# The second unit of gathers starts with 36 value blocks, and all picks of the second tile move into it

## The chip, the cores and the metric

The kernel runs on one core of one Trainium2 chip. The time is device microseconds of one execution; before the change it was 2441.34 us, the median of 3 runs (2440.86 to 2442.72). All data are float32.

## The reference, cut to what matters

One inference step of a trunk with two layers, for a prompt of 256 tokens and 8 x 8 sample tokens that share the weights. Layer 0 is a Mamba-2 mixer, layer 1 dilated attention over a shared K/V. After each mixer comes a PEER block, whose work fills most of the time: for each token 8 heads pick 16 experts out of 16384, and the rows of two tables are gathered.

```python
def block(xb):                                   # per token block, d_model 1024
    q = (xb @ w_query).reshape(blk, 8, 2, 128)
    s = jnp.einsum('thcd,ckd->thck', q, sub_keys)            # 128 scores twice
    top_s, top_i = lax.top_k(s, 16)
    cand = top_s[:, :, 0, :, None] + top_s[:, :, 1, None, :]
    best_s, best_j = lax.top_k(cand.reshape(blk, 8, 256), 16)
    idx = jnp.take_along_axis(cand_idx..., best_j, axis=-1)  # the picks
    gate = jax.nn.softmax(best_s, axis=-1)
    ue, ve = expert_u[idx], expert_v[idx]                    # 128 rows of 1024 each per token
    act = jax.nn.gelu(jnp.einsum('td,thkd->thk', xb, ue))
    return jnp.einsum('thk,thkd->td', gate * act, ve)
```

h = h + peer(rmsnorm(h)) is followed by a gated per-layer embedding, and in between the layers by the K/V projection.

## The kernel before, in words

The 320 tokens are three tiles: 0 and 1 with 128 prompt tokens each, 2 with 64 sample tokens. The program has a front part (norm, input projection, convolution, scan, until about 485 us) and then seven phases that are paced by gathers. A unit is one layer and one tile, (0,0), (0,1), (0,2), (1,0), (1,1), (1,2), and has 128, 128, 64, 128, 128, 64 blocks of two kinds:

- a key block ("u"): POOL gathers 128 rows of `peer_u`, one per token of the tile, for one of the picks; DVE multiplies them with the token's u and sums (`dot`, L2137; the vector u lies in PSUM, copied there by `show_u`, L2160);
- a value block ("v"): POOL gathers the 128 rows of `peer_v` of one token, and PE adds them, weighted by the token's coefficients, into sum banks (`combine`, L1072). The coefficients are made by DVE after the unit's last dot (`gelu`, L2147 to L2153), turned by PE, and laid out by ACT in batches of 16 (`place_batch`).

Phase ph gathers the keys of unit ph and the values of unit ph-1. `phase_blocks(ph)` writes the order by hand: with LEAD 6 it begins with key blocks, then mixes both kinds in proportion, and ends with the last values. All blocks go through one ring of 14 row slots: POOL (L2491) waits until the slot's former block is used (`slot_free`), and, at every 32nd key block, until the picks of the next quad are there (`expert`).

Beside the blocks each engine runs side work as a generator that is advanced by `due(ph, i)` steps after block i: SIDE_STEPS[ph] steps spread evenly over the phase's blocks. All engines walk the same list of blocks, but each waits only for what it uses: DVE passes a value block without waiting, PE a key block. Side work in phase 0 is `late()` (output projection, norm and queries of tiles 1 and 2) with the rest of the picks of tile 0, then the first 12 steps of `select(0, 1)`; in phase 1 the rest of it and `select(0, 2)`; in phases 2, 3 and 4 `chain(0..2)` (embedding, K/V, queries, attention, output, queries and scores of layer 1) with the picks of the tile before; in 5 and 6 the last embeddings. A quad of picks (`pick_quad`: two heads) is five steps on DVE: two top-16 searches of the halves, one of the candidates, two that turn positions into expert numbers; `finish_select` normalises the gates and turns the row numbers. `select` opens with two steps in which PE makes scores and ACT takes them, empty on DVE.

Weights come on SP's queue through a ring of four 1 MB slots; SP loads the next when PE has used one. At the end of phases 1 to 5 DVE copies the closed sums into h (`take_peer`) and then the next u.

Of the kernel before, what the change touches and what calls it, by code (L numbers as in the profile page):

```python
# [131 lines left out]
def build(nc, I, O, counts):  # L132
# [3 lines left out]
    with ctx:  # L136
# [179 lines left out]
        UNITS = ((0, 0), (0, 1), (0, 2), (1, 0), (1, 1), (1, 2))  # L316
        BLOCKS = (128, 128, 64)
        PSLOTS = 14
        LEAD = 6
        COLS = 32  # L320
        BATCH = 16
        HPT = (8, 8, 4)
# [1 line left out]
        def phase_blocks(ph):  # L324

            nu = BLOCKS[UNITS[ph][1]] if ph < 6 else 0
            nv = BLOCKS[UNITS[ph - 1][1]] if ph > 0 else 0
            i = j = 0
            while i < nu or j < nv:
                if j == nv or (i < nu and (i - LEAD) * nv <= j * nu):  # L330
                    yield "u", ph, i
                    i += 1
                else:
                    yield "v", ph - 1, j
                    j += 1
# [40 lines left out]
        def select_steps(t, first=0):  # L376
            return 5 * (HPT[t] // 2 - first) + 2 + (2 if first == 0 else 0)

        LATE_STEPS = 10 + 5 + 9
        EARLY_PICKS = 2 + 5 * 2  # L380

        SIDE_STEPS = (LATE_STEPS + EARLY_PICKS, select_steps(1) - EARLY_PICKS + select_steps(2), chain_steps(0), chain_steps(1), chain_steps(2), 11, 11)
        SEL = 11328
        sc = area(SEL, 2, 4, 128)
        top_v = area(SEL + 1024, 4, 16)
# [139 lines left out]
        PHASE_LEN = [sum(1 for _ in phase_blocks(ph)) for ph in range(7)]  # L525

        def due(ph, i):

            upto = lambda k: SIDE_STEPS[ph] * k // PHASE_LEN[ph]
            return upto(i + 1) - upto(i)  # L530

        def beside_half(a, b):
# [19 lines left out]
        def _(pe):  # L552
# [572 lines left out]
                    pe.wait_ge(*freed(("late_q", b)))  # L1125
                yield

            second_select = select(0, 1)

            def first_select():  # L1130
                for _ in range(8):
                    yield
# [2 lines left out]
            def beside(ph):  # L1135
                if ph == 0:
                    yield from both(late(), first_select())
                    for _ in range(EARLY_PICKS):
                        next(second_select)
                        yield  # L1140
                elif ph == 1:
                    yield from second_select
                    yield from select(0, 2)
                elif ph == 2:
                    yield from chain(0)
                elif ph < 5:
                    yield from beside_half(chain(ph - 2), ask_rest(ph - 3))
                else:
                    yield from embed(1, ph - 5)
# [211 lines left out]
        def _(act):  # L1361
# [372 lines left out]
                            freeing(act.activation(qTS[:, b, :], bank[:, 128:192], ACT.Copy), ("late_q", b))  # L1734
                    yield

            second_select = select(0, 1)

            def first_select():
                for _ in range(8):  # L1740
                    yield
# [2 lines left out]
            def beside(ph):  # L1744
                if ph == 0:
                    yield from both(late(), first_select())
                    for _ in range(EARLY_PICKS):
                        next(second_select)
                        yield
                elif ph == 1:  # L1750
                    yield from second_select
                    yield from select(0, 2)
                elif ph == 2:
                    yield from chain(0)
                elif ph < 5:
                    yield from beside_half(chain(ph - 2), ask_rest(ph - 3))
                else:
                    yield from embed(1, ph - 5)
# [33 lines left out]
        def _(dve):  # L1792
# [560 lines left out]
                for _ in range(4 + 9):  # L2353
                    yield

            second_select = select(0, 1)

            def first_select():
                yield from early_picks
                yield from finish_select(0, 0)  # L2360
# [1 line left out]
            def beside(ph):  # L2362
                if ph == 0:
                    yield from both(late(), first_select())
                    for _ in range(EARLY_PICKS):
                        next(second_select)
                        yield
                elif ph == 1:
                    yield from second_select
                    yield from select(0, 2)  # L2370
                elif ph == 2:
                    yield from chain(0)
# [177 lines left out]
```

How the kernel before makes its waits and increments, by code:

```python
        def claim(pe, key):  # L178
            b = turn[0] % ring[0]
            turn[0] += 1
            bank_uses[b] += 1
            jobs[key] = b, bank_uses[b]
            if bank_uses[b] > 1:
                pe.wait_ge(bank_free[b].sem, bank_uses[b] - 1)
            return banks[:, b, :]
# [8 lines left out]
        def filled(eng, key):  # L194
            eng.wait_ge(*full_at(key))
            return banks[:, jobs.get(key, (0, 1))[0], :]
# [58 lines left out]
        def weight(pe, key, user):  # L255
            i = load_index[key]
            last_user[i] = user
            pe.wait_ge(w_ready[i % NW].sem, 16 * (i // NW + 1))
            return slot_view(i)
# [4 lines left out]
        def load_weights(sp, upto):  # L264
            while load_sent[0] < upto:
                i = load_sent[0]
                if i >= NW:
                    user = last_user[i - NW]
                    if user is not None and user[0] == "read":
                        sp.wait_ge(*part_read.at(user))
                    else:
                        sp.wait_ge(*full_at(user))
                sp.dma_start(slot_view(i), loads[i][0]).then_inc(*w_ready[i % NW].mark(by=16))
                load_sent[0] += 1
# [216 lines left out]
            def s(ins, sig=None, key=None):  # L491
                sig = sig or order
                ins.then_inc(*sig.mark(key))
                eng.wait_ge(sig.sem, sig.n)
# [1 line left out]
            def freeing(ins, key):  # L496
                ins.then_inc(*free(key))
                eng.wait_ge(*freed(key))
# [1353 lines left out]
            def conv(b):  # L1852
                dve.wait_ge(*freed(("xbc", b)))
                if b >= 3:
```

## Time and profile before

| | |
|---|---|
| median of 3 runs | 2441.34 us |
| profiled execution, span (the only time it has) | 2443.1 us |
| PE busy | 1741.4 us (71%) |
| DVE busy | 1569.0 us (64%) |
| POOL busy | 1340.1 us (55%) |
| ACT busy | 260.7 us (11%) |
| DMA packets | 859.09 MB, mean 352 GB/s |

The 40 slices of the page, 61 us each, show the stages. The last three lines are the granted TensorE clock in tenths of full speed, the DMA's busy share in tenths, and the rate. The front part takes the first eight slices; from the ninth on the DMA is at nine tenths or more, with a dip in the twelfth.

```profile
PEclk9999899596756666689889887787877978699999
DMA  4332257399979999999999999999999999999997
GB/s 162 111 131 70 94 181 257 119 407 417 417 268 407 420 420 419 420 409 416 416 419 416 413 415 364 419 416 417 416 414 420 408 415 386 396 419 420 419 419 294
```

### The profile page before, as it was taken

The numbers are of one execution on the slowest core, as the hardware profiler recorded it, in microseconds if no ns is written. First come the engines' busy times: TensorE is split into PE (matmuls) and PEld (weight loads), VectorE is DVE, ScalarE is ACT, GpSimd is POOL, SyncE is SP. The second block draws the span as 40 slices with busy tenths as digits, with TensorE's granted clock in tenths as the row PEclk, the third lists the DMA queues.
The fourth block names the chain that finished last, engine by engine and source line by source line (L and its number), as shares of the span: only waits on it lengthen the run. The fifth ranks groups of instructions, "written<-read, shape, count | busy, mean of one in ns | idle before, by whom it ended". The sixth has DMA issues, their size and how long they took to land.

```text
span 2443.1 us, 22858 instructions
## 1 busy us (share of the span) xinstructions
PE 1741.4 (71%) x7437; PEld 762.4 (31%) x7437; DVE 1569.0 (64%) x3812; ACT 260.7 (11%) x628; POOL 1340.1 (55%) x1496
## 2 busy tenths in 40 slices
PE   7999799494406666678788676886756767556678
PEld 4577658334400010022335223451213412001112
DVE  2388777999798757652644898878765644733321
ACT  2133212001000000011110111110011100000000
POOL 0011653266547777755665556665645664677774
PEclk9999899596756666689889887787877978699999
DMA  4332257399979999999999999999999999999997
GB/s 162 111 131 70 94 181 257 119 407 417 417 268 407 420 420 419 420 409 416 416 419 416 413 415 364 419 416 417 416 414 420 408 415 386 396 419 420 419 419 294
DMA packets 270247, 859.09 MB, mean 352 GB/s; under 512 B 26288, under 2 KB 31344, under 8 KB 270128
## 3 DMA queue, kind: packets, MB, share of 16 engines
q0 software_dynamic: 184320, 671.17, 67.9%
q1 hardware_dynamic: 85808, 186.46, 20.3%
q8 instruction: 60, 0.98, 0.2%
q14 instruction: 59, 0.48, 0.1%
HBM read 845.26 MB, written 12.17 MB: 351 GB/s over the span
## 4 chain that ended last, share of the span: by engine, by line
POOL 23%; DMA 18%; PE 11%; issue 9%; DVE 8%; ACT 0%; SPq 0%; POOLq 0%; DVEq 0%; ACTq 0%
POOL arena L2491 23%; DMA arena<-peer_v,arena 11%; PE banks L880 4%; DVE arena L2137 3%; PE banks L1072 3%; DMA wring<-w_q 2%; DMA arena<-peer_u,arena 2%; DMA wring<-ple_w_gate 1%; DMA wring<-peer_w_query 1%; PE banks L820 1%; DMA wring<-w_o 1%; PE banks L989 1%; DVE arena L1951 1%; PE banks L558 1%; DVE arena L1948 1%
## 5 line engine op out<-in xcount | busy, mean ns | idle before, releaser
L2137 DVE SCALAR_TENSOR_TENSOR arena<-arena,banks 128x1024 f32<-128x1024 f32 x640 | 763.1, 1219 | 451.5 <-DMA arena<-peer_u,arena 445.1
L1072 PE MATMUL banks<-arena 128*32 128x512 f32 x2560 | 703.5, 726 | 383.3 <-DMA arena<-peer_v,arena 376.9
L2491 POOL DMA_INDIRECT arena<-peer_u,arena x640 | 606.2, 947 | 386.2 <-issue 186.4
L2491 POOL DMA_INDIRECT arena<-peer_v,arena x640 | 607.4, 949 | 351.1 <-issue 173.4
L1072 PEld LDWEIGHTS banks<-arena 128*32 128x32 f32 x2560 | 93.7, 117 | 870.3 <-DMA arena<-peer_v,arena 704.9
L880 PE MATMUL banks<-wring,uT 128*128 128x512 f32 (+3 forms) x448 | 217.5, 634 | 40.7 <-DMA wring<-w_q 17.8
L558 PE MATMUL banks<-cst,arena 128*128 128x128 f32 (+2 forms) x349 | 61.3, 330 | 147.3 <-DVE arena L2153 82.2
L634 PE MATMUL banks<-uT,wring 128*128 128x320 f32 x512 | 139.1, 433 | 0.0
L880 PEld LDWEIGHTS banks<-wring,uT 128*128 128x128 f32 (+1 forms) x448 | 78.0, 184 | 188.2 <-issue 153.5
L2424 POOL COPY arena<-arena 128x3 f32<-128x3 f32 x32 | 6.0, 188 | 207.5 <-ACT arena L1416 207.5
L634 PEld LDWEIGHTS banks<-uT,wring 128*128 128x128 f32 x512 | 96.7, 190 | 39.8 <-issue 0.4
L558 PEld LDWEIGHTS banks<-cst,arena 128*128 128x128 f32 (+2 forms) x349 | 47.5, 171 | 196.3 <-DVE arena L2153 82.4
L820 PE MATMUL banks<-uT,wring 128*128 128x128 f32 x512 | 70.5, 297 | 8.6 <-issue 8.6
L820 PEld LDWEIGHTS banks<-uT,wring 128*128 128x128 f32 x512 | 65.2, 207 | 33.9 <-issue 33.9
L602 PE MATMUL banks<-wring,uT 128*128 128x512 f32 (+1 forms) x256 | 73.8, 501 | 0.0
L558 PE MATMUL banks<-cst,u 128*128 128x128 f32 (+1 forms) x164 | 29.5, 348 | 58.9 <-DVE u L1818 55.9
L1948 DVE MAX8 arena<-arena 128x8 f32<-128x128 f32 (+1 forms) x208 | 60.7, 333 | 13.7 <-ACT arena L1449 12.7
L1951 DVE FIND_INDEX8 arena<-arena 128x8 uint32<-128x128 f32 (+1 forms) x208 | 67.4, 336 | 0.0
L1100 PE MATMUL banks<-wring,uT 128*64 128x512 f32 (+1 forms) x128 | 60.2, 623 | 3.2 <-DVE uT L1923 3.2
L2188 DVE TENSOR_SCALAR arena<-arena 128x512 f32<-128x512 f32 (+1 forms) x10 | 4.5, 455 | 87.9 <-ACT arena L1565 87.8
L1120 PE MATMUL banks<-uT,wring 128*128 128x192 f32 x256 | 46.5, 347 | 11.5 <-issue 10.5
L2137 DVE DVE_READ_ACCUMULATOR arena<-arena,banks 128x1 f32 x640 | 52.5, 82 | 0.0
(270 smaller groups left out, 1883.2 us busy)
## 6 DMA issues: line engine op xcount, KB each, us to landing
wring<-peer_w_query SPq DMA_DIRECT2D x40, 1024.0 KB, 18.4
wring<-ssm_w_in SPq DMA_DIRECT2D x24, 1024.0 KB, 7.2
wring<-w_q SPq DMA_DIRECT2D x18, 1024.0 KB, 20.4
wring<-ssm_w_out SPq DMA_DIRECT2D x16, 1024.0 KB, 9.1
wring<-ple_w_gate SPq DMA_DIRECT2D x12, 1024.0 KB, 12.2
arena<-peer_u,arena POOLq DMA_INDIRECT x640, 11.6
arena<-peer_v,arena POOLq DMA_INDIRECT x640, 9.9
out_sample_ssm<-arena SPq DMA_DIRECT2D x16, 512.0 KB, 3.8
```

The source lines that it names most:

```text
L558: mm = pe.transpose(bank[0:c, col:col + r], src, ident[0:r, 0:r])
L602: mm = pe.matmul(out, uT[:, kk, OFF[t]:OFF[t] + ROWS[t]], cols, start=(kk == 0), stop=(kk == KD - 1))
L634: mm = pe.matmul(acc[:, 0:NTOK], w[k // 4][:, k % 4, j * 128:(j + 1) * 128], uT[:, k, :], start=(k == 0), stop=(k == KD - 1))
L820: mm = pe.matmul(bank[:, 0:R], w[k // 4][:, k % 4, (b % 4) * 128:(b % 4 + 1) * 128], uT[:, k, OFF[t]:OFF[t] + R], start=(k == 0), stop=(k ...
L880: mm = pe.matmul(bank[0:ROWS[t], 0:w.shape[2]], uT[:, kk, OFF[t]:OFF[t] + ROWS[t]], w[:, k, :], start=(kk == 0), stop=(kk == kchunks - 1))
L1072: mm = pe.matmul(sums(t, at, half), place_of(t, at), rows_buf[:, k, half * 512:(half + 1) * 512], start=at < spots(t), stop=False, skip_gr ...
L1100: mm = pe.matmul(acc[t][0:ROWS[t], :], uT[:, kk, OFF[t]:OFF[t] + ROWS[t]], w[:, k, :], start=(kk == 0), stop=(kk == 15))
L1120: mm = pe.matmul(bank[:, 0:192], w[k // 4][:, k % 4, (b % 4) * 128:(b % 4 + 1) * 128], uT[:, k, 128:320], start=(k == 0), stop=(k == KD - 1))
L1948: step(j, dve.max(out_v[:, o], values))
L1951: step(j, dve.max_index(out_i[:, o], out_v[:, o], values))
L2137: dve.scalar_tensor_tensor(rows_buf[:, k, :], rows_buf[:, k, :], 1.0, u_now, ALU.mult, ALU.mult, accum_out=pact[:, n % 2, at:at + 1]).then ...
L2491: pool.indirect_dma_start(rows_buf[:, k, :], None, tables[kind], bass.IndirectOffsetOnAxis(ap=rows, axis=0))\
```

## The change

Three edits in numbers and one in the generators. LEAD becomes a value for each phase, -36 for phase 1: a key block may only come when 36 value blocks are behind. So phase 1 is 36 value blocks, 92 pairs, and 36 key blocks. The early steps of `select(0, 1)` go from phase 0 to the start of phase 1, and SIDE_STEPS becomes 24 and 38 for the first two phases (36 and 26 before). SPREAD is new: the steps are spread over the first 104, 152, 192, 192, 192, 192, 64 blocks of a phase, or its length if that is less. The phases have 128, 256, 192, 192, 256, 192 and 64 blocks, so this shortens the spread in phases 0, 1 and 4.

```diff
-        LEAD = 6
+        LEAD = (6, -36, 6, 6, 6, 6, 6)
@@ phase_blocks
+            ahead = LEAD[ph]
-                if j == nv or (i < nu and (i - LEAD) * nv <= j * nu):
+                if j == nv or (i < nu and (i - ahead) * nv <= j * nu):
@@
         LATE_STEPS = 10 + 5 + 9
-        EARLY_PICKS = 2 + 5 * 2
-        SIDE_STEPS = (LATE_STEPS + EARLY_PICKS, select_steps(1) - EARLY_PICKS + select_steps(2), chain_steps(0), chain_steps(1), chain_steps(2), 11, 11)
+        SIDE_STEPS = (LATE_STEPS, select_steps(1) + select_steps(2), chain_steps(0), chain_steps(1), chain_steps(2), 11, 11)
+        SPREAD = (104, 152, 192, 192, 192, 192, 64)
@@ due
-            upto = lambda k: SIDE_STEPS[ph] * k // PHASE_LEN[ph]
+            upto = lambda k: min(SIDE_STEPS[ph], SIDE_STEPS[ph] * k // min(SPREAD[ph], PHASE_LEN[ph]))
@@ beside, on PE, ACT and DVE alike
-            second_select = select(0, 1)
                 if ph == 0:
                     yield from both(late(), first_select())
-                    for _ in range(EARLY_PICKS):
-                        next(second_select)
-                        yield
                 elif ph == 1:
-                    yield from second_select
+                    yield from select(0, 1)
                     yield from select(0, 2)
```

POOL, from its last work for the scan (L2470, after it L2456) into the gathers. Before:

```order
L2470 TENSOR_TENSOR arena<-arena,small 128x1024 x2
L2491 DMA arena<-peer_u,arena 128x1024 x135
L2491 DMA arena<-peer_v,arena 128x1024
L2491 DMA arena<-peer_u,arena 128x1024
L2491 DMA arena<-peer_v,arena 128x1024
L2491 DMA arena<-peer_u,arena 128x1024
```

After:

```order
L2456 TENSOR_TENSOR arena<-arena,small 128x1024 x2
L2477 DMA arena<-peer_u,arena 128x1024 x128
L2477 DMA arena<-peer_v,arena 128x1024 x36
L2477 DMA arena<-peer_u,arena 128x1024
L2477 DMA arena<-peer_v,arena 128x1024
L2477 DMA arena<-peer_u,arena 128x1024
```

The 128 key gathers of unit 0 were followed by 7 of unit 1; now 36 value gathers of unit 0 stand between.

DVE, at the seam of phases 0 and 1 (TENSOR_TENSOR to SCALAR_TENSOR_TENSOR of 128x128 is the end of the GELU, 128x512 and 128x32 are steps of a quad of picks, the COPY is the next u). Before:

```order
L2150 TENSOR_SCALAR arena<-arena 128x128
L2151 TENSOR_TENSOR arena<-arena 128x128
L2153 SCALAR_TENSOR_TENSOR arena<-arena 128x128
L1982 TENSOR_TENSOR arena<-arena,cst 128x512
L1985 TENSOR_TENSOR arena<-arena 128x512
L1986 TENSOR_REDUCE arena<-arena 128x32
L1989 SCALAR_TENSOR_TENSOR arena<-arena 128x32
L1990 TENSOR_SCALAR arena<-arena 128x32
L1993 TENSOR_TENSOR arena<-arena 128x32
L2160 COPY banks<-u 128x1024
L2137 SCALAR_TENSOR_TENSOR arena<-arena,banks 128x1024 x8
```

After:

```order
L2128 SCALAR_TENSOR_TENSOR arena<-arena,banks 128x1024 x76
L2138 TENSOR_TENSOR arena<-arena 128x128
L2139 TENSOR_SCALAR arena<-arena 128x128
L2140 TENSOR_TENSOR arena<-arena 128x128
L2141 TENSOR_SCALAR arena<-arena 128x128
L2142 TENSOR_TENSOR arena<-arena 128x128
L2144 SCALAR_TENSOR_TENSOR arena<-arena 128x128
L2151 COPY banks<-u 128x1024
L1939 MAX arena<-arena 128x8 x2
L1942 MAX_INDEX arena<-arena 128x8 x2
L1946 MATCH_REPLACE arena<-arena 128x128 x2
```

Before, the tenth step of the picks stood right after the GELU and the other nine between the dots of unit 0. Now 76 dots follow each other, and the first pick stands behind the copy of u.

DVE, at the seam of phases 4 and 5 (64-wide rows close the picks of unit (1,2); three COPYs are `take_peer`). Before:

```order
L2102 TENSOR_REDUCE small<-arena 128x4
L2103 RECIPROCAL small<-small 128x4
L2104 TENSOR_TENSOR arena<-arena,small 128x64
L2092 TENSOR_SCALAR arena<-banks 64x64
L2093 TENSOR_SCALAR arena<-banks 64x64
L1797 COPY small<-cst 128x1
L2165 COPY h<-banks 128x512
L2166 COPY h<-banks 64x512
L2167 COPY h<-banks 64x512
L2160 COPY banks<-u 128x1024
```

After:

```order
L2083 TENSOR_SCALAR arena<-banks 64x64
L2084 TENSOR_SCALAR arena<-banks 64x64
L1788 COPY small<-cst 128x1
L2128 SCALAR_TENSOR_TENSOR arena<-arena,banks 128x1024 x29
L2138 TENSOR_TENSOR arena<-arena 128x128
L2139 TENSOR_SCALAR arena<-arena 128x128
L2140 TENSOR_TENSOR arena<-arena 128x128
L2141 TENSOR_SCALAR arena<-arena 128x128
L2142 TENSOR_TENSOR arena<-arena 128x128
L2144 SCALAR_TENSOR_TENSOR arena<-arena 128x128
```

The picks ended after the phase's last dot; now 29 dots of the phase stand behind them.

## Rows read from the trace of the kernel before

**Rows 1.** Page, part 3: DMA queues with packets, MB, share of 16 engines.

```profile
q0 software_dynamic: 184320, 671.17, 67.9%
```

**Rows 2.** Windows (engines' busy us with instructions, PEclk, DMA share, GB/s), around 700 us.

```profile
560.00:580.00 20.00, 3.01 (x16) 2.49 (x16) 19.07 (x46) 3.99 (x8) 8.72 (x10) 0.50 1.03 415
680.00:700.00 20.00, 0.00 (x0) 0.00 (x0) 19.66 (x50) 0.60 (x1) 8.96 (x10) 0.50 0.82 282
700.00:720.00 20.00, 0.00 (x0) 0.00 (x0) 19.62 (x57) 0.00 (x0) 8.36 (x10) 0.50 0.77 265
720.00:740.00 20.00, 7.61 (x31) 2.69 (x33) 19.43 (x50) 1.65 (x5) 10.14 (x12) 0.59 0.65 214
740.00:1020.00 280.00, 185.84 (x481) 23.03 (x479) 196.27 (x470) 3.15 (x10) 211.67 (x225) 0.67 1.03 419
```

**Rows 3.** Waits, 656 to 730 us: who for whom, us in total, times, longest.

```profile
PE banks L558 <- DVE arena L2153: 82.2, 1, 82.2
POOL arena L2491 <- DVE arena L2137: 31.4, 17, 5.0
```

**Rows 4.** Timeline of POOL: start us, us, operation, idle before and releaser.

```profile
742.23 0.94 POOL L2491 DMA_INDIRECT arena<-peer_u,arena  x1 [0.30 <-issue]
743.47 0.93 POOL L2491 DMA_INDIRECT arena<-peer_v,arena  x1 [0.31 <-issue]
```

**Rows 5.** Timeline of DVE, dots without side work.

```profile
591.08 1.22 DVE L2137 SCALAR_TENSOR_TENSOR arena<-arena,banks 128x1024 f32<-128x1024 f32 x1
592.22 1.22 DVE L2137 SCALAR_TENSOR_TENSOR arena<-arena,banks 128x1024 f32<-128x1024 f32 x1
```

**Rows 6.** Timeline of DVE, first pick step of quads 0 and 1.

```profile
656.24 0.48 DVE L1948 MAX8 arena<-arena 128x8 f32<-128x128 f32 x2
...
692.52 0.48 DVE L1948 MAX8 arena<-arena 128x8 f32<-128x128 f32 x2
```

**Rows 7.** Windows of line L2137 alone: DVE busy with dots in that stretch.

```profile
656.24:692.50 36.26, 20.97 (x37) 0.50 0.96 379
```

**Rows 8.** Timeline of DVE, PE and ACT after unit 0's last dot.

```profile
721.65 0.29 DVE L2147 TENSOR_TENSOR arena<-arena 128x128 f32<-128x128 f32 x1
726.31 1.23 DVE L2160 COPY banks<-u 128x1024 f32<-128x1024 f32 x1
...
724.67 1.94 PE L1072 MATMUL banks<-arena 128*32 128x512 f32 x8 [0.69 <-ACT arena L1716]
726.53 2.08 PE L713 MATMUL banks<-arena 128*128 128x128 f32 x8
...
728.69 0.60 ACT L1449 ACTIVATE arena<-banks 128x512 f32<-128x512 f32 x1 [3.82 <-PE banks L713]
```

**Rows 9.** Windows of 10 us in which the rate falls, phases 3 to 5.

```profile
1480.00:1490.00 10.00, 0.00 (x0) 0.00 (x0) 9.45 (x21) 0.00 (x0) 5.14 (x5) 0.50 0.73 276
1490.00:1500.00 10.00, 4.84 (x23) 3.26 (x23) 9.76 (x20) 2.28 (x4) 4.86 (x6) 0.50 0.79 250
2050.00:2060.00 10.00, 10.00 (x53) 3.75 (x51) 2.44 (x16) 1.95 (x4) 1.61 (x2) 0.84 0.71 278
2110.00:2120.00 10.00, 6.52 (x24) 1.03 (x24) 9.90 (x16) 1.38 (x3) 4.64 (x5) 0.73 0.90 331
2120.00:2130.00 10.00, 6.10 (x20) 0.86 (x18) 5.38 (x11) 0.38 (x1) 7.53 (x9) 0.75 0.98 365
```

**Rows 10.** Line L2491 from 780 to 1000 us: idle before it, and landing.

```profile
  issue: 53.7, 176
...
DMA to landing us min/median/max: 7.0/7.6/8.2
```

**Rows 11.** Windows of phase 3, its first third, and phase 4.

```profile
1344.00:1459.00 115.00, 76.85 (x225) 28.84 (x223) 106.49 (x311) 13.14 (x26) 61.85 (x66) 0.84 1.03 414
1344.00:1663.00 319.00, 230.02 (x947) 117.36 (x947) 266.07 (x651) 43.33 (x92) 185.77 (x195) 0.80 1.01 406
1663.00:2099.00 436.00, 300.50 (x1251) 101.08 (x1243) 285.30 (x734) 43.97 (x100) 239.58 (x252) 0.79 1.02 411
```

More of the change, by code:

```diff
@@ L1735, in late @@
                     yield
-            second_select = select(0, 1)
             def first_select():
@@ L1746, in beside @@
                     yield from both(late(), first_select())
-                    for _ in range(EARLY_PICKS):
-                        next(second_select)
-                        yield
                 elif ph == 1:
-                    yield from second_select
+                    yield from select(0, 1)
                     yield from select(0, 2)
@@ L2354, in late @@
                     yield
-            second_select = select(0, 1)
             def first_select():
@@ L2364, in beside @@
                     yield from both(late(), first_select())
-                    for _ in range(EARLY_PICKS):
-                        next(second_select)
-                        yield
                 elif ph == 1:
-                    yield from second_select
+                    yield from select(0, 1)
                     yield from select(0, 2)
```

## The prediction, as it was made before the change was run

> **What bounds the kernel now.** I read the queues first: all 1280 gathers, 128 rows of 4 KB each, take 67.9% of the time of the 16 DMA engines [rows 1]. Then I cut the span into windows. From 740 to 1020 us the DMA share is 1.03 and the rate 419 GB/s: one gather is 128 x 4096 bytes = 524 KB, so 1.25 us of that rate. POOL issues one gather in 0.94 us and starts the next 1.24 us after the last [rows 4], so two things of the same pace stand behind each other, and any time in which POOL or the DMA stands idle is lost for good. From 500 us on the run is a transfer of a fixed number of bytes, and the question is only where the rate falls under 419.
>
> It falls at the seam of the first two units: 282, 265 and 214 GB/s in three windows of 20 us [rows 2]. In these DVE is busy 19.4 to 19.7 of 20 us, and PE does nothing before 720. The waits say the same: POOL stood 31.4 us in 17 pieces for a dot product (L2137) to free a row slot, and PE 82.2 us for the coefficients of unit 0 (L2153) [rows 3]. DVE is the bound there because it does two things at once: the last dots of unit 0 and the first two quads of picks of unit 1. Smaller holes: 276 and 250 GB/s from 1480 to 1500 in phase 3, 278 from 2050 to 2060, and 331 and 365 from 2110 to 2130 at the seam of phases 4 and 5 [rows 9].
>
> **The change part by part.** No operation is added or removed; bytes, gathers, dots and picks stay as many. Three things move.
>
> (a) The seam of phases 0 and 1. The 12 early steps (2 empty, 10 of picks) leave phase 0. One quad of picks runs from 656.24 to 692.52, 36.3 us [rows 6], of which dots take 20.97 [rows 7], so it costs DVE 15.3 to 15.7 us; I take 15.6, and two quads are 31. Dots alone start 1.14 us apart [rows 5], less than the 1.25 us in which the DMA delivers one, so without the picks DVE keeps up and phase 0 ends at the DMA's pace. POOL goes on with 36 value gathers of unit 0, for which the row numbers are ready, so nothing holds the DMA. The loss that goes is that of the three windows: 20 us x (419-282 + 419-265 + 419-214)/419 = 6.5 + 7.4 + 9.8 = 23.7 us.
>
> What is late next there? The value blocks need the coefficients. After the last dot the GELU starts (721.65); PE's first combines come at 724.67 and take 1.94 us for two blocks at half clock, so 0.97 us each, under 1.25; then PE makes the scores in 2.08 us and ACT takes the first at 728.69 [rows 8]. So the first slot comes free some 4 us after the last dot, while 13 slots ahead are issued, 13 x 1.25 = 16 us of transfers: covered. The next wait is POOL's on the experts of unit 1's first quad, before its first key gather. By the same rows the scores reach DVE about 8 us after the last dot, and a quad without dots is 15.6: 24 us. The gather that needs it stands 36 blocks = 45 us behind, less the 7.6 us that a gather takes from issue to landing [rows 10]: 37 us. Covered by 13 us.
>
> The picks of unit 1 now fall into 152 blocks. DVE does 9 of 38 steps in the 36 value blocks without waiting; the rest come at one step in 4 blocks. From there to the end of quad 3 are 13 steps with about 42 us of picks, beside 26 dots x 1.14 = 30: 72 us of DVE in 52 blocks = 65 us of DMA. DVE falls behind by 7 us. What it may fall behind: 14 slots x 1.24 = 17.4, less 7.6 for the landing and about 2.3 for the wait and the dot itself, is 7.5, and a little of the 7.6 is queue. So it is just covered; I price it at 0, bounds 0 to 7.
>
> The last 36 blocks of phase 1 are keys alone, 1.14 against 1.25 us. The coefficients of unit 1 now come only at the end, followed by the copy of the sums (three copies of half the size of u's, an estimate of 0.6 each) and u (1.23 us [rows 8]): DVE pauses for about 2 (GELU) + 1.9 + 1.2 = 5 us plus a dot. That again fits into the 7.5. Bounds 0 to 5, I take 0.
>
> In phase 0 the norm for tiles 1 and 2, for which PE's late queries wait, moves from the 42nd to the 52nd dot, 10 x 1.14 = 11 us later. At 560 to 580, where the norm stands now and DVE is full, the rate is 415, and PE is empty from 680 to 720 [rows 2], so its queries have 40 us of room. This costs 0; bounds 0 to 4.
>
> (b) Phase 4. SPREAD makes its 100 steps of chain(2) fit into the first 192 of 256 blocks, which the change's name doesn't say. Phase 4 takes 436 us with DVE busy 285 [rows 11]. Of the 285, 128 dots are 146, so 139 is side work, 134 without the seam's own. In the new first 192 blocks stand about 99 dots = 113, together 247 us. The DMA needs there 192 x 1.25 = 240 and the other loads, 436 - 256 x 1.25 = 116: 356 us. DVE is then busy 69%, where phase 3 has 266 of 319 = 83% [rows 11] and where a third with 106.5 of 115 still moves 414 GB/s. A step takes 356/100 = 3.6 us, in phase 3 319/86 = 3.7. So the density is one that the trace knows, and it knows a price: one hole of 10 x (419-276 + 419-250)/419 = 7.4 us in phase 3 [rows 9], where PE waits for a run of DVE steps. In return the last picks no longer lie on the seam to phase 5: 2110 to 2130 lost 2.1 + 1.3 = 3.4, which goes, as 64 blocks without side work stand between. The hole at 2050 to 2060 (3.4) comes with PE full and DVE empty: PE stands behind with its side work, in order, and the gathers restart after it; it moves with its steps and stays. I take -3.4 for the seam and +2 for new holes; bounds -7 (both holes go) and +7.
>
> (c) The steps within phases 2, 3, 5 and 6 stand as before: 0.
>
> Sum against the profiled execution: 2443.1 - 23.7 - 3.4 + 2 = 2418.0. The profiled span is 1.8 us above the median of the runs, 2441.3, so -25.1 gives 2416.2 there.
>
> **The rule that speaks against it.** POOL's issue takes 0.94 us and the gap behind it 0.30 [rows 4], with DVE 70% busy with dots and picks from 740 to 1020 [rows 2], and the gaps stay at that: 53.7 us in 176 of them, 0.31 each [rows 10]. By the Trainium skill, SBUF — State Buffer, "SBUF: two separate sides", a VectorE operation in a two-port mode locks GpSimd out so that it can't write the descriptors of its own DMAs, and the DMA starves. By that rule, picks that now run without a pause beside 36 gathers would slow them; by the rows they don't. The rival it gives is the fourth one below.
>
> **The rivals.**
> 1. Phase 4 gives back more: its chain at 1.92 blocks a step puts PE's in-order waits closer together, and two or three holes of the phase 3 kind open (7.4 us each), 15 to 20 us. For it: the hole at 2050 is of that kind, with PE full and POOL busy only 1.6 of 10 us [rows 9], and DVE and PE answer each other in most steps. Against: the same step time in phase 3 costs one. Time: 2441.3 - 23.7 - 3.4 + 13 = 2427. Chance 0.13.
> 2. The picks in phase 1 outrun the slots: the 7 us lag, plus a step that begins just as a row lands (3 us on average), goes past the 7.5. Loss 5 to 7, time 2422. It is within my range; chance 0.10.
> 3. Phase 4 gains all: the holes at 2050 and 2110 both go and none opens. Time 2441.3 - 23.7 - 7 = 2411. Chance 0.06.
> 4. The lock: two quads of picks are 31 us of DVE without a dot between; if POOL stands for half of that, 16 us are lost of the gain, 2432. Chance 0.02.
> 5. Slower. Phase 4 is bound by round trips and not by bytes: if a step can't go faster than the 4.4 us it takes now (436/100), 192 blocks take 440 us and the last 64 another 80, 520 against 436, so 84 - 25 = 59 us slower, 2500. It decides from a step time of about 3.9 us on (25 us more than 3.6 x 100). Phase 3's 3.7 speaks against it. Chance 0.02.
> 6. The change doesn't do what it says: POOL's list shows the 36 value gathers and DVE's list shows unit 0 ending on 76 dots without a pick, so this has no chance worth a number; a stall at the seam that only moves to the first key gather of unit 1 would need the picks to take 13 us longer than their rows. Time 2430, chance 0.01.
>
> **How the numbers follow.** My forecast has 0.66, rivals as given. The likeliest is 2416. Its own range is 2411 to 2422, by the bounds of (b) and a part of those in (a). To leave no more than 2 in 10 out, I take in rivals 2 and most of 3 and 1: 2408 to 2427. What a measurement of this kernel tells from no change is about 0.2%, 4.9 us; all but rival 5 are faster by more, as the costliest of the others ends at 2432. Faster 0.96, same 0.02, slower 0.02.
>
> **What would show it.** Right: 415 GB/s or more in every window from 500 us to the end of unit 1's picks; the last dot of unit 0 near 695 instead of 721; the first key gather of unit 1 issued around 732 without a wait on DVE; DVE idle for about 17 us before it; a gather of phase 2 lands 24 us earlier than now; after phase 4 no window under 400 at the seam. Wrong: POOL waiting on L2137 in the first 150 blocks of phase 1 (rival 2), POOL's issue over 1.24 beside picks (rival 4), windows under 400 in the first 192 blocks of phase 4 with PE idle or POOL waiting on L1072 (rivals 1 and 5).

## The result, and the profile after

The changed kernel takes 2430.56 us (median of 5 runs, 2429.15 to 2434.47) against 2441.34 of the kernel before beside it (also 5 runs, 2440.76 to 2449.61): a ratio of 0.9944, 95% interval 0.9927 to 0.9961. In a second comparison it was 0.9952 (0.9935 to 0.9970). It is 0.56% faster where the forecast had 1.0%; the time lies 3.6 us above the upper end of the range, 2427. The profiled execution has a span of 2432.7 us, 10.4 under the 2443.1 of before.

The slices of the page of after, of 61 us each (granted clock in tenths, DMA share in tenths, GB/s), answer to those shown of before:

```profile
PEclk9999899696777666589799787797878875799999
DMA  4331257399999999999999999999999999999997
GB/s 162 109 134 70 94 174 258 124 387 417 416 420 419 420 417 420 420 385 416 403 418 415 416 416 369 418 415 417 404 392 418 403 380 388 419 420 420 420 419 295
```

The 268 of the twelfth slice before is now 420. New are 385 and 403 in the 18th and 20th (seam of phases 1 and 2, and 1160 to 1180 us), and 404, 392, 403 and 380 from the 29th on (phase 4). Windows of after (columns as in [rows 2]):

```profile
680.00:700.00 20.00, 0.45 (x1) 0.18 (x1) 19.43 (x35) 0.31 (x1) 14.21 (x15) 0.50 1.03 420
700.00:720.00 20.00, 17.13 (x88) 4.67 (x88) 13.66 (x59) 2.17 (x6) 12.72 (x13) 0.88 1.03 418
720.00:740.00 20.00, 17.25 (x74) 3.27 (x72) 6.92 (x38) 0.83 (x2) 15.14 (x16) 1.00 1.03 420
...
1030.00:1040.00 10.00, 5.76 (x20) 2.18 (x24) 9.45 (x27) 1.20 (x2) 4.70 (x5) 0.50 0.89 347
1040.00:1050.00 10.00, 10.00 (x38) 3.24 (x31) 5.53 (x10) 0.00 (x0) 7.54 (x9) 0.87 0.92 303
...
1760.00:1770.00 10.00, 7.44 (x34) 1.98 (x37) 1.26 (x1) 1.53 (x3) 2.95 (x4) 1.00 0.70 229
...
1970.00:1980.00 10.00, 9.07 (x52) 3.71 (x49) 1.99 (x14) 2.19 (x5) 3.01 (x4) 1.00 0.70 281
1980.00:1990.00 10.00, 3.91 (x35) 1.49 (x32) 9.86 (x41) 0.60 (x1) 5.65 (x6) 0.91 0.90 325
2010.00:2020.00 10.00, 0.00 (x0) 0.00 (x0) 9.55 (x23) 0.00 (x0) 4.24 (x4) 0.50 0.92 361
2020.00:2030.00 10.00, 7.67 (x33) 1.63 (x33) 9.73 (x23) 0.49 (x2) 6.34 (x8) 0.67 0.90 313
...
2090.00:2100.00 10.00, 4.62 (x17) 0.92 (x15) 4.96 (x7) 1.89 (x5) 7.53 (x8) 0.87 1.02 419
```

The three windows of 282, 265 and 214 GB/s [rows 2] are at 418 to 420, and the seam of phases 4 and 5 is clean (419 against 331 and 365 [rows 9]). What was gained there is in part lost in the others. A window in which the rate is well under 419 GB/s is called a hole below, and what it costs is its length x (419 - rate)/419.

Since all 1280 gathers are of one size, the finest view is how far they have got. Each gather leaves 16 completion records in the trace (20480 for 1280). All these records are put in order of time; the time of record 16 x (n + 1) in the kernel before, less the same in another kernel, is the gain at gather n. The table gives it in us at five of them, less what it was at gather 0, since the front part, which no kernel here changes, starts the gathers up to 4 us apart from run to run. The last column is what phase 4 changes, gather 1088 less gather 768 (its first); a negative number is a loss against the kernel before.

The kernels are named by the first part of their names below; after_again is the changed kernel measured a second time, with f1, g1 and h1.

| kernel | median us, ratio (95%) | 160 | 384 | 416 | 768 | 1088 | phase 4 |
|---|---|---|---|---|---|---|---|
| after | 2430.56, 0.9944 (0.9927 to 0.9961) | 23.9 | 23.6 | 20.5 | 19.5 | 11.6 | -7.9 |
| after_again | 2433.41, 0.9952 (0.9935 to 0.9970) | 23.2 | 22.3 | 18.8 | 18.2 | 7.8 | -10.4 |
| e1 | 2423.82, 0.9918 (0.9897 to 0.9940) | 23.4 | 21.5 | 18.7 | 18.5 | 19.5 | +1.0 |
| e2 | 2451.52, 1.0025 (1.0010 to 1.0039) | -0.1 | -0.2 | -0.9 | -2.1 | -6.8 | -4.7 |
| e3 | 2427.38, 0.9933 (0.9913 to 0.9954) | 23.8 | 16.3 | 17.9 | 15.5 | 15.1 | -0.4 |
| e4 | 2424.71, 0.9922 (0.9904 to 0.9940) | 23.9 | 22.0 | 19.3 | 17.8 | 17.1 | -0.7 |
| f1 | 2423.89, 0.9913 (0.9897 to 0.9929) | 23.6 | 23.1 | 19.2 | 18.5 | 17.5 | -1.0 |
| g1 | 2446.85, 1.0009 (0.9997 to 1.0022) | 1.3 | 1.3 | -4.7 | -3.6 | -3.5 | +0.1 |
| h1 | 2452.57, 1.0031 (1.0018 to 1.0044) | 23.2 | 22.1 | 18.5 | 17.1 | -12.2 | -29.3 |
| s1 | 2429.59, 0.9944 (0.9931 to 0.9956) | 23.5 | 11.8 | 13.7 | 11.9 | 13.7 | +1.8 |
| s2 | 2441.12, 0.9991 (0.9978 to 1.0003) | 23.5 | 21.6 | 18.5 | 16.5 | 4.6 | -11.9 |
| s3 | 2428.51, 0.9942 (0.9929 to 0.9955) | 23.9 | 21.5 | 18.0 | 15.6 | 14.0 | -1.6 |
| s4 | 2423.22, 0.9917 (0.9904 to 0.9930) | 23.9 | 23.7 | 20.0 | 17.0 | 16.9 | -0.1 |
| k1 | 2424.07, 0.9918 (0.9902 to 0.9934) | 23.7 | 22.3 | 19.5 | 18.2 | 21.2 | +3.0 |
| k2 | 2429.58, 0.9938 (0.9923 to 0.9953) | 24.0 | 23.2 | 19.6 | 19.6 | 14.3 | -5.3 |

Each row is one profile, and this sets what a small difference is worth. after and after_again are one kernel and differ by 2.5 us in phase 4. The five kernels with 256 blocks and 14 slots that differ only before phase 4 (e1, e3, f1, s1, s4) lie between -1.0 and +1.8 there. The seven with the same phase 1 (both of after, e1, e4, h1, k1, k2) lie between 21.5 and 23.6 at gather 384.

For after the steps add up: 23.9 at the first seam, 0.3 lost in phase 1, 3.1 at the seam of phases 1 and 2, 1.0 in phases 2 and 3, 7.9 in phase 4, and 1.4 at the start: 10.2 of the 10.4.

### The profile page after: what moved, and what is told of

It is laid out like the page before. It is cut to its first block and busy times, and to the rows that moved or that the text cites. A ratio compares the mean times of both kernels' runs of the same rounds, so it can differ in the third digit from the quotient of the medians.

```text
span 2432.7 us, 22858 instructions
## 1 busy us (share of the span) xinstructions
PE 1714.0 (70%) x7437; PEld 762.8 (31%) x7437; DVE 1572.1 (65%) x3812; ACT 261.0 (11%) x628; POOL 1348.2 (55%) x1496
## 5 line engine op out<-in xcount | busy, mean ns | idle before, releaser
L1073 PE MATMUL banks<-arena 128*32 128x512 f32 x2560 | 673.1, 713 | 299.7 <-DMA arena<-peer_v,arena 294.6
L1073 PEld LDWEIGHTS banks<-arena 128*32 128x32 f32 x2560 | 91.8, 116 | 759.0 <-DMA arena<-peer_v,arena 589.7
L821 PE MATMUL banks<-uT,wring 128*128 128x128 f32 x512 | 69.1, 293 | 10.2 <-issue 10.2
L1121 PE MATMUL banks<-uT,wring 128*128 128x192 f32 x256 | 47.2, 350 | 11.5 <-issue 10.4
L559 PEld LDWEIGHTS banks<-cst,u 128*128 128x128 f32 (+1 forms) x164 | 24.3, 196 | 94.2 <-DVE u L1809 67.1
## 6 DMA issues: line engine op xcount, KB each, us to landing
wring<-peer_w_query SPq DMA_DIRECT2D x40, 1024.0 KB, 17.5
```

The costliest lines, as they stand in the source:

```text
L559: mm = pe.transpose(bank[0:c, col:col + r], src, ident[0:r, 0:r])
L821: mm = pe.matmul(bank[:, 0:R], w[k // 4][:, k % 4, (b % 4) * 128:(b % 4 + 1) * 128], uT[:, k, OFF[t]:OFF[t] + R], start=(k == 0), stop=(k ...
L1073: mm = pe.matmul(sums(t, at, half), place_of(t, at), rows_buf[:, k, half * 512:(half + 1) * 512], start=at < spots(t), stop=False, skip_gr ...
L1121: mm = pe.matmul(bank[:, 0:192], w[k // 4][:, k % 4, (b % 4) * 128:(b % 4 + 1) * 128], uT[:, k, 128:320], start=(k == 0), stop=(k == KD - 1))
```

## The experiments

**Which part of the change costs: phase 4.** e1_tile2_256 gives back its 256 blocks, e4 takes 224, h1 160 (the edit of e1; the other two differ in that number alone):

```diff
-        SPREAD = (104, 152, 192, 192, 192, 192, 64)
+        SPREAD = (104, 152, 192, 192, 256, 192, 64)
```

> The changed kernel with the side steps of phase 4 spread over all 256 blocks again (SPREAD[4] 192 to 256), all else as changed. In the changed kernel's trace, phase 4 (1680 to 2100 us) loses about 17 us of gather time in windows under 419 GB/s, against 9.6 in the kernel before; the lead at block 0 of phase 4 is 18 us and at its end 10. Theory A (the denser side steps of phase 4 cost these 8 us): about 2422.5 us, 8 below the changed kernel, the holes around 1970 and 2010 go, and the seam of phases 4 and 5 has its small hole (3.4 us) back. Rival B (phase 4 lost its lead because it was entered 18 us earlier and its other loads come at another time, not because of the density): 2430, unchanged. Rival C (the forecast before the run): the density gains 1.4 us, so 2432.

> The changed kernel with the side steps of phase 4 in 224 of 256 blocks. Theory A in its simple form (loss grows with density): halfway, about 2426.5. Theory A in its other form (loss comes from single steps that meet in-order waits, by chance of their place): off the line between 192 and 256 by more than 3 us to either side. Rival B: 2430.

> The changed kernel with the side steps of phase 4 in its first 160 blocks and not 192 (1.6 blocks a step). Measured from the block times: 256 lost nothing, 224 lost 0.5 us, 192 lost 8. Theory A (TensorE's in-order waits while value slots are held; once the blocks between two steps are fewer than what hides a step, the loss grows fast): 20 us or more against 256, 2445, ratio about 1.000. Rival B (192 met an unlucky place): loss as at 224 or 192, ratio 0.992 to 0.995.

e2_before_tile2_192 puts the denser spread alone into the kernel before:

```diff
-            upto = lambda k: SIDE_STEPS[ph] * k // PHASE_LEN[ph]
+            upto = lambda k: min(SIDE_STEPS[ph], SIDE_STEPS[ph] * k // min(192, PHASE_LEN[ph]))
```

> The kernel before with one part of the change alone: the side steps of each phase are squeezed into its first 192 blocks at most; phases 2, 3 and 5 have 192 blocks, 192 or fewer anyway, so phase 4 changes, and phase 1 (256 blocks, 26 steps) has its picks a third denser as well. Theory A: phase 4 costs 8 us more than before, 2449, and phase 1 changes nothing, as the DMA is full there. Rival B (phase 4 lost only by its earlier entry): 2441. Rival C (the forecast before the run): 2440.

Phase 4's change against before is +1.0 us with 256 blocks, -0.7 with 224, -7.9 and -10.4 with 192 (two profiles) and -29.3 with 160. Theory A holds, and not as a straight line: nearly nothing down to 2.2 blocks a step, then a steep fall. Rival B and the forecast's +1.4 fall. In e2 the phase loses 4.7 with the old entry, so that the density is enough to make a loss without the rest of the change; but the loss is less than the 8 expected, and whether the earlier entry adds the other 3 to 6 is open. Its other 2.1 are lost in phases 1 to 3, where kernels with one and the same code differ by as much. e1 is faster than before by 0.8% (0.9918) where the changed kernel has 0.9944 and 0.9952, though the intervals of e1 and the changed one touch; those of f1 (below) and after_again, measured together, don't, but f1 differs in phase 1 too.

**One place or a pace?** k1 makes only steps 1 to 50 of phase 4 dense, k2 only steps 51 to 100 (instead of the even spread; the rest of each line, for the other phases, is cut at the three dots):

```diff
+            upto = lambda k: (min(50, 50 * k // 96) + min(50, 50 * max(0, k - 96) // 160)) if ph == 4 else ...   # k1
+            upto = lambda k: (min(50, 50 * k // 128) + min(50, 50 * max(0, k - 128) // 96)) if ph == 4 else ...   # k2
```

> The changed kernel, with steps 1 to 50 of phase 4 in 96 blocks (as dense as in the change, 1.92 blocks a step) and steps 51 to 100 in the other 160 (3.2 a step). In the changed kernel the gather rate falls at 1760 to 1770 and 1795 (about step 29, TensorE's projections and combines, 5.3 us), 1885 to 1900 (step 68, 1.8), 1975 to 1985 (step 89, scores, 5.5) and 2015 to 2025 (step 98, picks, 3.9); with 256 blocks the last two are there too, with 4.1 and 2.5. Theory A (single places, where in-order waits of TensorE or a run of VectorE steps hold more blocks than the slots cover): the hole at step 29 stays, 4 to 6 us over e1_tile2_256, the late ones shrink under 4.1 and 2.5; the phase loses 3 to 6 us more than with 256. Rival B (a pace that the phase can't hold for long): the second half makes it good, within 1 us of 256.

> The changed kernel, with steps 1 to 50 of phase 4 in 128 blocks (2.56 a step, as without the change) and steps 51 to 100 in 96 (1.92 a step), so the side work ends at block 224 as in e4_tile2_224. Theory A: the hole at step 29 goes (under 1 us), those at steps 68, 89 and 98 are as in the changed kernel, 1.8, 5.5 and 3.9 us, less 2.5 for a seam without picks: the phase loses 3 to 5 us more than with 256; k1 and k2 together make the 8 to 10 of the changed kernel. Rival B: as e4_tile2_224, 0.5 us.

The window from 1760 to 1770 in e1, k1 and k2, with the seam of phases 4 and 5 in k1 and the place of the scores (step 89) in k2:

```profile
1760.00:1770.00 10.00, 6.61 (x21) 1.74 (x20) 5.99 (x14) 1.22 (x2) 5.55 (x6) 0.94 1.04 416
```

```profile
1760.00:1770.00 10.00, 7.60 (x37) 1.96 (x37) 2.47 (x3) 1.53 (x3) 4.27 (x5) 1.00 0.73 233
...
2090.00:2100.00 10.00, 6.65 (x24) 0.76 (x20) 9.96 (x18) 0.14 (x2) 6.48 (x7) 0.88 0.98 383
```

```profile
1760.00:1770.00 10.00, 6.59 (x22) 1.64 (x19) 5.86 (x14) 1.22 (x2) 4.69 (x5) 0.93 1.03 415
2010.00:2020.00 10.00, 7.95 (x68) 3.59 (x66) 7.87 (x38) 2.28 (x6) 5.08 (x6) 1.00 0.71 240
```

The hole at step 29 is there when its half is dense (233) and gone when it isn't (415, 416). In e1 and k2 that step itself comes some 12 us later, and their windows from 1770 to 1790 are at 419 and 422. The late holes follow their half. So the holes stand at single places of the side work. For the sum, k1 went as its rival B had it: 2424.07 us beside e1's 2423.82, and not the 3 to 6 more of theory A. Its phase gains 3.0, since at 3.2 blocks a step the late holes, which cost about 7 us in e1, shrink to between 1 and 2 (383 at the seam). k2 loses 6.3 against e1, where its rival B had 0.5 and theory A 3 to 5. The two halves together make 4.3 less than e1, and the changed kernel 9 to 11; the gap is larger than the scatter, so the holes also act on each other. What happens at step 29 of after, first TensorE's timeline:

```profile
1756.55 3.62 PE L881 MATMUL banks<-wring,uT 128*64 128x512 f32 x8 [0.93 <-DMA wring<-w_q]
1760.10 1.05 PE L1073 MATMUL banks<-arena 128*32 128x512 f32 x4
1763.71 3.65 PE L881 MATMUL banks<-wring,uT 128*64 128x512 f32 x8 [2.56 <-DMA wring<-w_q]
1767.29 1.91 PE L1073 MATMUL banks<-arena 128*32 128x512 f32 x12
```

GpSimd's timeline in the same stretch:

```profile
1755.90 0.94 POOL L2477 DMA_INDIRECT arena<-peer_v,arena  x1 [6.47 <-PE banks L1073]
1757.15 0.94 POOL L2477 DMA_INDIRECT arena<-peer_u,arena  x1 [0.31 <-issue]
1761.43 0.94 POOL L2477 DMA_INDIRECT arena<-peer_v,arena  x1 [3.34 <-PE banks L1073]
1762.67 0.94 POOL L2477 DMA_INDIRECT arena<-peer_u,arena  x1 [0.30 <-issue]
1768.62 0.94 POOL L2477 DMA_INDIRECT arena<-peer_v,arena  x1 [5.00 <-PE banks L1073]
```

TensorE takes one block (4 matmuls of L1073) between two projections of 3.6 us, and waits for the weights of each, in order. The value rows behind it keep their slots, and GpSimd issues two gathers in 5.5 and then 7.2 us. While weights flow the DMA is full all the same: the window from 1740 to 1760 is at 416 GB/s. From 1760 on the DMA records hold hardly any weights (7 GB/s of them in the first 5 us), those few gathers are all that is left, and the window is at 229. SyncE had its last weights issued by 1741 and issues the next load at 1767, after waiting 26.9 us for TensorE. The same happens in e1 12 us later: TensorE takes one block between projections of 5.3 and 3.7 us (1768 to 1779), GpSimd waits 4.2 and 3.2 us for it, SyncE waits 27.6 us, and the DMA stays at 419. So this order alone makes no hole. In e1 a gather issued from 1760 to 1770 takes some 18 us to land, in after 7 to 8: I take it that what is still queued in the DMA covers the place, and that the denser steps have used it up. This is read from the rows and from the number of blocks, and neither TensorE's order nor the queue was changed by itself.

**Do the slots cover it?** s2 is the changed kernel and s3 is e1, each with PSLOTS = 13 and not 14.

> The changed kernel with 13 row slots and not 14: 1.24 us less of gathers between an engine's pause and a waiting GpSimd. Theory A (in phase 4 TensorE and VectorE pause for their side steps in order, and only the slots cover it): phase 4's loss grows from 8 to 13 us or more, seams by 1 us each, together 10 us over the changed kernel: ratio 0.998 to 1.001. Rival B (phase 4 with 192 is bound by its other loads, or by an engine's work, and the slots don't matter there): within 3 us of the changed kernel, 0.9945 to 0.9965.

> e1_tile2_256 with 13 row slots and not 14, as the pair of s2_after_13_slots. Theory A: with 2.56 blocks a step the pauses of phase 4 are further apart than the slots need, so the loss there is 2 to 4 us, and with 1 us more at each seam it is 5 us above e1: ratio about 0.994. Rival B: as e1, 0.992. If it loses as much as s2 does against the changed kernel, the slots are a price of their own, with no bearing on the density.

By the table above s2 loses 3.2 us against after_again by gather 1088, 1.5 of them in phase 4; s3 loses 5.5 against e1, 2.6 in phase 4. By medians it is 0.39% and 0.24%. The slots don't tell the dense from the loose: theory A's 5 us more in s2's phase 4 did not come, and 1.5 and 2.6 are within the scatter of one profile. So these two runs don't show that the slots are what covers phase 4's steps.

**The first seam.** g1_values_first_only is the kernel before with the order of the blocks alone; the 10 steps of picks stay in phase 0:

```diff
-        LEAD = 6
+        LEAD = (6, -36, 6, 6, 6, 6, 6)
-                if j == nv or (i < nu and (i - LEAD) * nv <= j * nu):
+                if j == nv or (i < nu and (i - LEAD[ph]) * nv <= j * nu):
```

> The kernel before with one part of the change alone: phase 1 begins with 36 value blocks (and ends with 36 key blocks), while the 12 early steps with the picks of unit 1's first two quads stay in phase 0 and phase 4 keeps 256 blocks. Theory A (the forecast's: VectorE is the bound at the seam, since it does picks and the last dots of unit 0 at once): the 23.7 us of the three windows from 680 to 740 stay, nothing is gained there, and the keys-only end costs 3 at the seam of phases 1 and 2: 2441 to 2445, a ratio of 1.000 to 1.002. Rival B (GpSimd waits there for the row numbers of unit 1's keys, so values first are enough): the gain of 23 us comes without moving a pick, 2421, ratio 0.992.

```profile
680.00:700.00 20.00, 0.00 (x0) 0.00 (x0) 19.69 (x51) 0.60 (x1) 9.23 (x10) 0.50 0.79 279
700.00:720.00 20.00, 0.00 (x0) 0.00 (x0) 19.62 (x55) 0.00 (x0) 8.36 (x10) 0.50 0.78 265
720.00:740.00 20.00, 14.10 (x85) 3.88 (x85) 16.12 (x66) 1.89 (x6) 12.02 (x13) 0.79 0.74 258
```

The first two windows of g1 are those of before and the third is at 258 and not 214. Values first gain 1.3 us, so moving the picks out is what the gain needs, as the forecast said. (At the seam of phases 1 and 2 g1 loses 6.0, where 3 were expected.) The move of the picks alone can't be run, since the key gathers of unit 1 would then wait for picks that stand behind them.

**The seam of phases 1 and 2.** e3_values_last keeps the 36 leading values and mixes the rest to the end, with phase 4 in 256:

```diff
-        LEAD = (6, -36, 6, 6, 6, 6, 6)
+        LEAD = (6, 6, 6, 6, 6, 6, 6)
+        FIRST = (0, 36, 0, 0, 0, 0, 0)
-                if j == nv or (i < nu and (i - ahead) * nv <= j * nu):
+                if j == nv or (j >= first and i < nu and (i - ahead) * (nv - first) <= (j - first) * nu):
```

> As e1_tile2_256, and phase 1 still begins with 36 value blocks, but the other 92 value blocks and the 128 key blocks are mixed evenly, so that the phase ends with values and not with 36 key blocks alone. Theory D: at the seam of phases 1 and 2 VectorE does the GELU, the copy of the sums and of u and then the norm in a row, and all 14 slots wait for its dots; with values at the end TensorE frees slots meanwhile, so the 4.5 us lost there (350 and 299 GB/s around 1030 to 1050) go, and most of the 2.2 around 1170: 5 us below e1, about 2417.5. Rival E: these holes belong to the picks being finished late or to the norm and scores of phase 2 and stay wherever the keys stand: as e1, 2422.5. Rival F: fewer keys at the end means a denser mix of dots and picks in the middle of phase 1, where VectorE then falls behind: 5 us above e1, 2427.

The seam is clean, but 6 to 7 us are lost around 800 us. Both D and F seemed right, so f1 was made, e3 with FIRST[1] = 40 and SPREAD[1] = 208:

> All that the runs so far point to: phase 1 begins with 40 value blocks, the other 88 values are mixed evenly with the 128 keys to the end, the picks of phase 1 take 208 blocks and not 152, and phase 4 has its steps in 256. In e3_values_last the first mixture lost 7.4 us around 780 to 820, where VectorE is 97% busy. Theory D: per block it had 128/220 = 0.58 dots x 1.14 us = 0.66 and six quads x 15.6 us / 152 = 0.62 of picks, 1.28 us against the 1.25 of a gather; with 208 blocks it is 0.66 + 0.45 = 1.11, so nothing is lost in phase 1 and the seam of phases 1 and 2 stays at 419 GB/s: some 3 us below e1_tile2_256, ratio about 0.9905. Rival E: the loss in e3 is of single long pick steps and stays at 5 or more: ratio 0.993.

The window at 800 in e3 and in f1, and the seam in f1:

```profile
800.00:820.00 20.00, 6.76 (x19) 0.95 (x21) 19.41 (x47) 0.31 (x1) 12.99 (x14) 0.59 0.97 362
```

```profile
800.00:820.00 20.00, 11.16 (x26) 1.09 (x24) 19.42 (x48) 0.00 (x0) 15.12 (x17) 0.59 1.03 420
...
1030.00:1040.00 10.00, 6.55 (x28) 2.36 (x28) 9.44 (x27) 1.19 (x2) 4.80 (x6) 0.50 0.82 287
1040.00:1050.00 10.00, 10.00 (x34) 3.43 (x27) 4.15 (x8) 0.00 (x0) 7.56 (x9) 0.93 0.97 335
```

The sum of dots and picks per block was right: 1.28 us loses, 1.11 doesn't. But the seam in f1 loses 5.8 us with the same mixed end that lost 0.8 in e3. Theory D on the seam falls: not the kind of the last blocks decides. The time from issue to landing differs between the two, 11.6 us and 7.3. s1 is f1 with one wait in GpSimd's loop, and tests that:

```diff
+                    if use * PSLOTS + k == 320:
+                        pool.wait_ge(gathered[(k - 1) % PSLOTS].sem, 16 * ((319 // PSLOTS) + 1))
```

> As f1_mixed_208, and in phase 1 GpSimd lets its queue run empty once: before the 321st gather (about 930 us) it waits for the landing of the 320th. In f1 a gather takes 11.6 us from issue to landing at 950 to 1020 us and the seam of phases 1 and 2 loses 5.8 us; in e3_values_last, where VectorE's lag had emptied the queues around 800 us, it is 7.3 us and 0.8. The kernel before has 8.2 and 1.3. Theory S (the 16 DMA engines have drifted apart in the long full stretch, a row is complete only with its slowest engine, so its slot comes free later and the 14 slots cover less of VectorE's pause at the seam): the drain costs 5 to 8 us at 930, the landing time falls to 7 to 8.5 us behind it, and the seam loses under 2; by the end 1 to 4 us above f1. Rival T (landing time and the seam's loss have nothing to do with each other): the landing falls or not, the seam loses 5 to 6 again, and the end is 5 to 8 us above f1.

The last issue before the pause and the first behind it:

```profile
927.28 0.94 POOL L2480 DMA_INDIRECT arena<-peer_v,arena  x1 [0.30 <-issue]
940.36 0.94 POOL L2480 DMA_INDIRECT arena<-peer_u,arena  x1 [12.13 <-DMA arena<-peer_v,arena]
```

From issue to landing, 945 to 1010 us, in s1 and then in f1:

```profile
DMA to landing us min/median/max: 6.3/6.4/6.9
```

```profile
DMA to landing us min/median/max: 11.4/11.5/12.5
```

The seam of phases 1 and 2 in s1, where f1 had 287 and 335:

```profile
1030.00:1040.00 10.00, 3.52 (x11) 0.62 (x11) 9.63 (x19) 2.27 (x6) 7.51 (x8) 0.78 1.03 421
1040.00:1050.00 10.00, 6.49 (x26) 2.75 (x27) 8.87 (x22) 1.19 (x2) 7.32 (x8) 0.54 1.03 420
```

One empty queue costs 11 us, more than the 5 to 8 expected, and behind it the landing time is 6.4 and the same seam loses 0.5. For this order of blocks theory S holds and rival T falls: with an emptied queue alone the seam's loss goes. s4 is the counterpart with keys at the end, e1 with SPREAD[1] = 190:

> e1_tile2_256 with the picks of phase 1 in 190 blocks and not 152. e1 loses 1.7 us between blocks 224 and 288, at 97% of VectorE (407 GB/s from 800 to 820): 0.5 dots x 1.14 + 94/152 of picks = 1.19 us a block against 1.25. With 190 it is 0.57 + 0.49 = 1.06. Theory D: the 1.7 us come back, 1.7 below e1, ratio 0.991. Rival T: the landing time rises instead, as in f1, and the seam of phases 1 and 2 takes them back: as e1.

Phase 1 stands at 23.7 at gather 384 where e1 has 21.5, though kernels with e1's phase 1 reach 23.6 too, so that this is not clear of the scatter. The landing time rose to 12.4, above the 10.0 to 10.8 of those seven, and the seam then lost 5.9 where they lose 4.4 to 5.3. So the expectation's rival T came, and the net is that of e1. Among the seven themselves those that lost 0.3 to 0.9 us by gather 384 (both of after, k2) land in 10.6 to 10.8 us behind it, and those that lost 1.1 to 1.9 (e1, e4, h1, k1) in 10.0.

## Why the prediction was right and wrong, step by step

- **Bound, and the seam of phases 0 and 1: right.** 23.7 us were forecast, 23.9 and 23.2 measured. The last dot of unit 0, the first pick, DVE's wait for the first dot of unit 1, and the first key gather of unit 1:

```profile
696.12 1.22 DVE L2128 SCALAR_TENSOR_TENSOR arena<-arena,banks 128x1024 f32<-128x1024 f32 x1
...
706.42 0.49 DVE L1939 MAX8 arena<-arena 128x8 f32<-128x128 f32 x2 [5.93 <-ACT arena L1445]
...
743.00 1.22 DVE L2128 SCALAR_TENSOR_TENSOR arena<-arena,banks 128x1024 f32<-128x1024 f32 x1 [15.84 <-DMA arena<-peer_u,arena]
...
731.91 0.94 POOL L2477 DMA_INDIRECT arena<-peer_u,arena  x1 [0.30 <-issue]
```

  695 and 732 were forecast; the wait before the first dot of unit 1 is 15.8 us (forecast 17). The picks begin 10.3 us after the last dot and not 8, which the 13 us of cover take up.
- **The picks in 152 blocks, priced 0 with bounds 0 to 7: right.** Between gathers 160 and 384 after loses 0.3 us, after_again 0.9, e1 1.9. Rival 2's mechanism showed fully at 1.28 us a block (e3, 7.5 us) and only faintly at the 1.19 of the change: from 780 to 1000 us GpSimd waits 2.0 us, in 3 pieces, for a dot, and e1 has one window at 407 GB/s.
- **The end of phase 1, priced 0 with bounds 0 to 5: wrong in size, 3.1 us.** The pause was rightly listed and too short, and its cover too large:

```profile
1020.46 1.22 DVE L2128 SCALAR_TENSOR_TENSOR arena<-arena,banks 128x1024 f32<-128x1024 f32 x1
...
1022.11 0.29 DVE L2138 TENSOR_TENSOR arena<-arena 128x128 f32<-128x128 f32 x1 [0.43 <-DVE arena L2128]
...
1023.94 0.69 DVE L2156 COPY h<-banks 128x512 f32<-128x512 f32 x1
...
1027.37 1.22 DVE L2128 SCALAR_TENSOR_TENSOR arena<-arena,banks 128x1024 f32<-128x1024 f32 x1
...
1035.96 1.28 DVE L1809 SCALAR_TENSOR_TENSOR u<-h,small,gain 128x1024 f32<-128x1024 f32 x1
...
1028.87 0.95 POOL L2477 DMA_INDIRECT arena<-peer_v,arena  x1 [1.60 <-DVE arena L2128]
...
1038.78 0.94 POOL L2477 DMA_INDIRECT arena<-peer_v,arena  x1 [3.45 <-DVE arena L2128]
```

  From dot to dot it is 6.9 us (5 plus a dot, 6.1, were forecast), and five dots later the norm of the new tile, 4.2 us, comes before the lag is made good; I had not listed it. The cover was worked out as 14 x 1.24 - 7.6 - 2.3 = 7.5 with the 7.6 us landing time of before [rows 10]. In after, at 950 to 1020 us, the landing time is 10.6 (below), which leaves 4.5 us of cover. That the landing time decides is shown by s1 for values mixed to the end; with keys at the end, as here, no queue was emptied, and the figures of s4 and of the seven kernels above agree with it:

```profile
DMA to landing us min/median/max: 10.5/10.6/11.6
```

- **Phase 4 (b): the step that failed.** It was priced -1.4, bounds -7 to +7, and costs 7.9 and 10.4. "The density is one that the trace knows" compared the mean time of a step, 3.6 against 3.7 us in phase 3. But phase 3's steps are of another tile: 86 steps in 192 blocks are 2.2 blocks a step, the density of e4, which lost next to nothing against before, while 100 in 192 are 1.92. So the density was one that the trace did not know. That blocks a step and not microseconds a step is the right measure is my reading; e4 also has the longer step, 399 us for 100, and no run tells the two apart. What the runs show is that the spread over 192 blocks costs 5 to 10 us (e2, after, after_again) and that over 256 or 224 nothing clear of the scatter. The hole at 2050, said to move and stay, did (1970 to 1990); that of 2110 went from the seam and came back at 2010 to 2030, 3.9 us; and a new one opened at step 29, 5.3 us.
- **Rival 1 is nearest to what happened**, with 0.13: the denser steps opened a new hole at step 29 (5.3 us), one of about 2 us at 1880 to 1900 that after_again doesn't have, and that of 2050 grew from 3.4 to 5.5. It named TensorE's in-order waits; the rows above show them beside an emptied DMA queue, and not as a cause by themselves. Its time was worked out with 13 us of holes, where its own sentence has 15 to 20. The 13 us, less the 3.4 us of the seam of phases 4 and 5, make 9.6 for the phase, against 7.9 and 10.4 measured, so the close number is in part luck; its time of 2427 is too low by the seam of phases 1 and 2, which it took at 0. Rival 5 had a floor of 4.4 us a step and a point of decision at 3.9: in after the 100 steps take 362 us, 3.6 each, and in h1 336, 3.4 each. There is no such floor.
- **Rival 4, the lock:** GpSimd's issue from 780 to 1000 us stays at a median of 0.941 us beside DVE 90% busy (144.7 of 160 from 740 to 900), and its issue gaps are 52.5 us in 172, 0.31 each. It didn't happen. By the Trainium skill, SBUF — State Buffer, "SBUF: two separate sides", GpSimd can't write its descriptors while a VectorE operation in a two-port mode runs. That is narrower than the rival made it, which took it for all dots and picks; no run here shows the mode of an operation, and the gaps of 0.31 us show no lock by these.
- **The range** failed since both misses have one sign, 9.3 and 3.1 us, and the first was given bounds from whole holes going or coming one at a time. Of the 14.7 us between the 2418.0 forecast for the profiled execution and its 2432.7, they are 12.4; 1.4 is the later start, 1.0 is lost in phases 2 and 3, and 0.3 in phase 1, while the first seam and the phases behind gather 1088 give 0.2 back each.

## What to carry to other kernels

When side work in an in-order engine is squeezed beside a full stream of transfers, count how many transfers pass between two of its steps: here the loss past the last safe spacing was steep, 224, 192 and 160 blocks cost 1, 8 to 10 and 29 us. Find the spacing where nothing is lost before using a phase's tail for anything else; here it paid to loosen the half that has the scores and picks (k2 lost 6.3 us by making it dense, k1 nothing by making the other half dense). When an earlier hole is closed, measure the landing time again before using it as cover for the next.

## What the runs showed that I had not expected

**While the DMA was full, the last part of each gather came 6 us behind the mean, and a later pause paid for it.** In f1 at 955 to 1015 us the mean over all completion records is 5.5 us after the issue, while the last of a gather's 16 comes at 11.5; in s1, behind the drain, it is 5.6 and 6.4. So the DMA is no fuller in f1. I read this as one or a few of its engines being some 5 to 6 us behind the others: in s1 a gather lands in 11.9, 12.2 and 12.0 us from 745, 800 and 900 us on, as in f1 to within 0.1, and in 6.4 behind the one pause. The trace doesn't say which engine a record belongs to, and what load set them apart wasn't tried. The rate is full in both, so windows don't show it; the landing time does. By the Trainium skill, DMA: Bandwidth & Descriptors, "Why a DMA increments its semaphore by 16 and not by 1", the engines of a transfer finish independently and only the full 16 means that the data is there; the two means agree with that.

**Closing holes was worth less than their sum.** With the values mixed to the end, the seam of phases 1 and 2 loses 1.3 us at a landing time of 8.2 (before), 1.7 at 9.0 (e2), 0.8 at 7.3 (e3), 0.5 at 6.4 (s1) and 5.8 at 11.6 (f1). With keys at the end it is 4.7 at 10.0 (e1), 5.9 at 12.4 (s4), but also 6.8 at 7.6 in g1, whose picks still run at the seam: the landing time is not the only thing that sets the loss. The 6 us by which e3 lost at 800 us gave 5 back at 1040; s1's 11 us gave 5.3.
